# Two pairs of heads share five attention items in the second mixer

### What does this kernel compute?

```python
def forgetting_mixer(h, w_in, b_f, w_out):
    proj = h @ w_in
    q, k, v = qkv[:, :, 0], qkv[:, :, 1], qkv[:, :, 2]
    log_f = jax.nn.log_sigmoid(proj[..., 3 * ATTN_WIDTH:] + b_f)
    c = lax.cumsum(log_f, axis=1)

    def block(args):
        qi, ci, n = args
        s = jnp.einsum('bihd,bjhd->bhij', qi, k) * scale
        s = s + ci[..., None] - ck[:, :, None, :]
        qpos = n * FOX_Q_BLOCK + jnp.arange(FOX_Q_BLOCK)
        s = jnp.where(key_pos[None, :] <= qpos[:, None], s, NEG_INF)
        p = jax.nn.softmax(s, axis=-1)
        return jnp.einsum('bhij,bjhd->bihd', p, vf)
    o = lax.map(block, (qb, cqb, jnp.arange(nq)))
    return o @ w_out
...
```

### What was edited?

Two pairs of heads, even and odd, now share five items: (even: blocks 0 and 2), (even: 3), (even: 1 and odd: 1), (odd: 0 and 2), (odd: 3), so that the eight pairs make 20 items and every item has 512 columns. The turned half of the middle item that belongs to the odd pair is kept in a new tile, `B_PT2`, copied by an instruction of its own, and its value products run with the next item. The first 15 items run through to their last values by themselves, spread over steps 0 to 69; the last five are spread over steps 66 to 86 with an empty tick behind their first scores. Loads and masks of the bias move to the places that fit the new items.

```diff
-            segs = [[(0, 0), (2, P)], [(1, 0)], [(3, 0)]] if p < SHARED else [[(qb, 0)] for qb in range(TB)]
-            B_LIST += [(p, s, i, i == len(segs) - 1) for i, s in enumerate(segs)]
+        for even in range(0, DT, 2):
+            odd = even + 1
+            B_LIST += [([(even, 0, 0), (even, 2, P)], even, None, [(even, 0, 0, 0), (even, 2, 0, P)]),
+                       ([(even, 3, 0)], None, None, [(even, 3, 0, 0)]),
+                       ([(even, 1, 0), (odd, 1, 2 * P)], None, even, [(even, 1, 0, 0)]),
+                       ([(odd, 0, 0), (odd, 2, P)], odd, None, [(odd, 1, 1, 0), (odd, 0, 0, 0), (odd, 2, 0, P)]),
+                       ([(odd, 3, 0)], None, odd, [(odd, 3, 0, 0)])]
+        B_STEPS, B_ITEMS, DUO = 88, len(B_LIST), 5
         def fetches(i):
+            duo, j = divmod(i, DUO)
+            return [entry for entry, there in ((("gate", 2 * duo + 2), j == 3), (("mask", 2 * duo + 2), j == 4),
+                                               (("gate", 2 * duo + 1), j == 0 and duo), (("mask", 2 * duo + 1), j == 1 and duo))
+                    if there and entry[1] < DT]
+        def kept_apart(n):
+            return n % DUO == 2
         def forget_ticks(lo, hi):
             ticks = []
-            for i in range(lo, hi):
+            for i in range(lo, hi + 3):
                 ticks.append([entry for entry, there in (
-                    (("norm", i - 1), 1 <= i <= B_ITEMS), (("scores", i), i < B_ITEMS),
-                    (("values", i - 3), 3 <= i), (("turned", i - 2, 0), 2 <= i < B_ITEMS + 2)) if there]
-                             + (fetches(i) if i < B_ITEMS else []))
-                if i == 0:
+                    (("norm", i - 1), lo < i <= hi), (("scores", i), i < hi),
+                    (("values", i - 3), lo + 3 <= i), (("turned", i - 2, 0), lo + 2 <= i < hi + 2)) if there]
+                             + (fetches(i) if i < hi else []))
+                if i == lo:
                     ticks.append([])
-                if 2 <= i < B_ITEMS + 2:
+                if lo + 2 <= i < hi + 2:
                     ticks.append([("turned", i - 2, 1)])
-        place_b(forget_ticks(0, B_FIRST[6]), 0, 64)
-        place_b(forget_ticks(B_FIRST[6], B_ITEMS + 3), 66, 86)
+        place_b(forget_ticks(0, 3 * DUO), 0, 69)
+        place_b(forget_ticks(3 * DUO, B_ITEMS), 66, 86)
...
                 elif kind == "values":
-                    for qb, c in segs:
+                    for p, qb, apart, c in products:
+                        turned_tile = B_PT2 if apart else B_PT
...
                     w = b_width(segs)
+                    if kept_apart(n):
+                        w = w // 2
+                        nc.scalar.activation(B_PT2[:, 1, :], PS[:, T_BANK, w:2 * w], ACT.Copy)
                     nc.scalar.activation(B_PT[:, 1, 0:w], PS[:, T_BANK, 0:w], ACT.Copy).then_inc(pt_copied, 1)
...
+                    if kept_apart(n):
+                        w = w // 2
+                        nc.vector.tensor_copy(B_PT2[:, 0, :], PS[:, T_BANK, w:2 * w])
                     nc.vector.tensor_copy(B_PT[:, 0, 0:w], PS[:, T_BANK, 0:w]).then_inc(pt_copied, 1)
```

More of the change, by code:

```diff
@@ L156, in program @@
         B_PT = a("B_PT", [P, 2, T])
+        B_PT2 = a("B_PT2", [P, 2, T // 2])
         B_CB = a("B_CB", [P, 4, T])
@@ L420, in program @@
         LO_ORDER = [0, 1, 2, 3, 6, 7, 8, 4, 5, 9, 10, 11]
-        SHARED = 6
         B_LIST = []
-        for p in range(DT):
-            segs = [[(0, 0), (2, P)], [(1, 0)], [(3, 0)]] if p < SHARED else [[(qb, 0)] for qb in range(TB)]
-            B_LIST += [(p, s, i, i == len(segs) - 1) for i, s in enumerate(segs)]
[L426 to L432, removed]
+        for even in range(0, DT, 2):
[6 more added lines that the diff above has]
+        B_STEPS, B_ITEMS, DUO = 88, len(B_LIST), 5
         def fetches(i):
[L436 to L439, removed]
+            duo, j = divmod(i, DUO)
+            return [entry for entry, there in ((("gate", 2 * duo + 2), j == 3), (("mask", 2 * duo + 2), j == 4),
+                                               (("gate", 2 * duo + 1), j == 0 and duo), (("mask", 2 * duo + 1), j == 1 and duo))
+                    if there and entry[1] < DT]
         def b_width(segs):
-            return sum(P * (qb + 1) for qb, _ in segs)
+            return sum(P * (qb + 1) for _, qb, _ in segs)
+        def kept_apart(n):
+            return n % DUO == 2
         B_SPOT = {}
@@ L1006, in forget @@
                 kind, n = entry[0], entry[1]
-                p, segs, first, last = b_item(n)
+                segs, opens_pair, _, products = B_LIST[n]
                 if kind == "scores":
-                    pe.wait_ge(qk_low, 4 * (p // 2) + 3 + p % 2)
+                    last_pair = segs[-1][0]
+                    pe.wait_ge(qk_low, 4 * (last_pair // 2) + 3 + last_pair % 2)
                     if n:
@@ L1013, in forget @@
                         pe.wait_ge(nc_ready, 1)
-                    tile = p % 4
-                    for qb, c in segs:
+                    for p, qb, c in segs:
+                        tile = p % 4
                         for i, (queries, keys) in enumerate(((B_QH, B_KH), (B_QH, B_KL), (B_QL, B_KH))):
@@ L1033, in forget @@
                     pe.wait_ge(pt_copied, B_FROM + 2 * n + 2)
[L1034 to L1038, removed]
+                    if opens_pair is not None:
+                        pe.wait_ge(v_ready, 28 + 4 * (opens_pair // 4))
+                        if opens_pair:
+                            pe.wait_ge(x_lo, 32 + opens_pair)
+                    for p, qb, apart, c in products:
+                        turned_tile = B_PT2 if apart else B_PT
                         for j in range(qb + 1):
@@ L1042, in forget @@
                                 mm = pe.matmul(PS[HD * h:HD * h + HD, O_BANK, qb * P:(qb + 1) * P],
-                                               B_V[:, p // 4, j, col:col + HD], B_PT[:, h, c + j * P:c + (j + 1) * P],
+                                               B_V[:, p // 4, j, col:col + HD], turned_tile[:, h, c + j * P:c + (j + 1) * P],
                                                start=j == 0, stop=j == qb)
@@ L1578, in forget @@
                     return
-                p, segs, first, last = b_item(n)
+                segs, _, p, _ = B_LIST[n]
                 if kind == "scores":
@@ L1582, in forget @@
                         act.wait_ge(nm_ready, B_FROM + 2 * n + h + 1)
-                        for i, (qb, c) in enumerate(segs):
+                        for i, (_, qb, c) in enumerate(segs):
                             tile = B_P[:, n % 3, h, c:c + P * (qb + 1)]
@@ L1592, in forget @@
                     w = b_width(segs)
+                    if kept_apart(n):
+                        w = w // 2
+                        nc.scalar.activation(B_PT2[:, 1, :], PS[:, T_BANK, w:2 * w], ACT.Copy)
                     nc.scalar.activation(B_PT[:, 1, 0:w], PS[:, T_BANK, 0:w], ACT.Copy).then_inc(pt_copied, 1)
-                elif kind == "values" and last:
+                elif kind == "values" and p is not None:
                     act.wait_ge(pv_done, A_ITEM0[6] + n + 1)
@@ L1609, in _ @@
                 entries = sorted(B_SPOT.get(g, ()), key=values_first) + late
-                late = [entry for entry in entries if entry in (("scores", B_FIRST[7] - 1), ("scores", B_ITEMS - 1)) and entry not in late]
+                late = [entry for entry in entries if entry in (("scores", B_ITEMS - 1),) and entry not in late]
                 for entry in entries:
@@ L2027, in _ @@
                         for h in range(2):
-                            for i, (qb, c) in enumerate(b_item(n)[1]):
+                            for i, (_, qb, c) in enumerate(B_LIST[n][0]):
                                 w = P * (qb + 1)
@@ L2457, in forget @@
                     return
-                p, segs, first, last = b_item(n)
+                segs, _, closed, _ = B_LIST[n]
                 if kind == "norm":
@@ L2464, in forget @@
                     dve.wait_ge(s_done, n + 1)
-                    dve.wait_ge(dg_ready, 2 * p + 2)
+                    dve.wait_ge(dg_ready, 2 * segs[-1][0] + 2)
                     ttr = nc.vector.tensor_tensor_reduce
                     for h in range(2):
-                        slot, bank = 2 * (p % 2) + h, S_BANK + h
-                        for i, (qb, c) in enumerate(segs):
-                            mx = B_MX[:, n % 2, h, i, :]
+                        bank = S_BANK + h
+                        for i, (p, qb, c) in enumerate(segs):
+                            slot, mx = 2 * (p % 2) + h, B_MX[:, n % 2, h, i, :]
                             if qb:
@@ L2483, in forget @@
                             dve.wait_ge(even_done, A_ITEM0[6] + n + 1)
-                        for i, (qb, _) in enumerate(segs):
+                        for i, (_, qb, _) in enumerate(segs):
                             mx = B_MX[:, n % 2, h, i, :]
@@ L2495, in forget @@
```

(6 more changed lines are left out.)

### What did one profiled run look like?

One profiled execution on the slowest core, in us unless ns is written; L12 is line 12 of the kernel. 1 busy time (PEld: TensorE's weight loads), 2 busy tenths in 40 slices (PEclk: granted clock), 3 DMA queues, 4 the chain that ended last, 5 costly groups with the idle time before them and its releaser, 6 DMA issues.

```text
span 2171.3 us, 27585 instructions
## 1 busy us (share of the span) xinstructions
PE 2160.9 (100%) x10792; PEld 1773.8 (82%) x10792; DVE 1222.6 (56%) x2106; ACT 857.6 (39%) x1455; POOL 437.7 (20%) x307
## 2 busy tenths in 40 slices
PE   9999999999999999999999999999999999999998
PEld 7788887888888888887777888888887888888887
DVE  5655557667644443266567544423698966555443
ACT  5334324436333232234444323222469564434432
POOL 3532233352401010133335101002300001110100
PEclk9999999999999999999999999999999999999999
DMA  5222223222233333332222233333333332322322
GB/s 172 78 69 78 82 79 118 83 69 76 90 97 97 97 97 97 97 117 88 79 78 86 91 97 97 98 97 97 97 102 112 98 102 88 93 77 82 94 78 88
DMA packets 87902, 201.51 MB, mean 93 GB/s; under 512 B 7736, under 2 KB 46904, under 8 KB 87776
## 3 DMA queue, kind: packets, MB, share of 16 engines
q1 hardware_dynamic: 83184, 189.62, 28.3%
q10 hardware_dynamic: 4592, 10.13, 1.5%
HBM read 197.54 MB, written 2.18 MB: 92 GB/s over the span
## 4 chain that ended last, share of the span: by engine, by line
PE 93%; DVE 4%; ACT 1%; issue 1%; POOL 1%; DMA 0%; SPq 0%; ACTq 0%; DVEq 0%; POOLq 0%
PE PS L630 52%; PE PS L696 6%; PE PS L698 5%; PE PS L697 5%; PE PS L721 2%; PE PS L722 2%; PE PS L723 2%; PE PS L779 1%; PE PS L769 1%; PE PS L793 1%; PE PS L1042 1%; PE PS L1030 1%; PE PS L1019 1%; PE PS L1106 1%; DVE WL L2076 1%
## 5 line engine op out<-in xcount | busy, mean ns | idle before, releaser
L2076 DVE TENSOR_TENSOR WL<-WR,WH 128x1024 fp32r<-128x1024 f32 x353 | 460.6, 1315 | 657.8 <-ACT WH L1356 657.3
L1356 ACT ACTIVATE WH<-WR 128x1024 fp32r<-128x1024 f32 x353 | 368.9, 1057 | 561.3 <-DMA WR<-in_ws 544.8
L630 PE MATMUL PS<-XH,WH 128*128 128x512 f32 x1040 | 406.9, 391 | 0.0
L630 PE MATMUL PS<-XL,WH 128*128 128x512 f32 x1040 | 404.7, 389 | 0.0
L630 PE MATMUL PS<-XH,WL 128*128 128x512 f32 x1040 | 404.7, 389 | 0.0
L630 PEld LDWEIGHTS PS<-XH,WH 128*128 128x128 f32 x1040 | 195.2, 188 | 43.0 <-issue 2.6
L630 PEld LDWEIGHTS PS<-XH,WL 128*128 128x128 f32 x1040 | 195.2, 188 | 40.7
L630 PEld LDWEIGHTS PS<-XL,WH 128*128 128x128 f32 x1040 | 195.3, 188 | 40.6 <-issue 0.7
L696 PE MATMUL PS<-XH,WH 128*128 128x512 f32 x544 | 220.7, 406 | 0.0
L698 PE MATMUL PS<-XH,WL 128*128 128x512 f32 x544 | 212.9, 391 | 0.0
L697 PE MATMUL PS<-XL,WH 128*128 128x512 f32 x544 | 212.1, 390 | 0.0
(11 more groups left out here) (388 smaller groups left out, 3795.1 us busy)
## 6 DMA issues: line engine op xcount, KB each, us to landing
WR<-in_ws SPq DMA_DIRECT2D x281, 512.0 KB, 3.5
WR<-in_ws SPq DMA_DIRECT2D x144, 256.0 KB, 3.3
B_CB<-gates ACTq DMA_DIRECT2D x8, 512.0 KB, 4.1
A_WB<-weight_rows_out ACTq DMA_DIRECT2D x24, 128.0 KB, 3.2
XTOK<-in_x SPq DMA_DIRECT2D x4, 512.0 KB, 5.9
out<-OUT SPq DMA_DIRECT2D x8, 256.0 KB, 2.0
R_D<-in_decay ACTq DMA_DIRECT2D x4, 256.0 KB, 2.6
GAIN<-in_post ACTq DMA_DIRECT2D x1, 512.0 KB, 4.9
```

Of the source, the lines that this page charges most:

```text
L630: mm = pe.matmul(PS[:, bank + o, :], l, r, start=first and kk == 0 and i == 0, stop=last and kk == 1 and i == 2)
L1356: nc.scalar.activation(WH[:, s, :], WR[:, s, :], ACT.Copy).then_inc(hi_ready, 1)
L2076: tt(WL[:, s, :], WR[:, s, :], WH[:, s, :].bitcast(F32), ALU.subtract).then_inc(lo_ready, 1)
```

### How fast was the old version?

| | before |
|---|---|
| runs (us) | 2175.18, 2173.26, 2173.2 |
| profiled execution: time, span (us) | 2173.4, 2171.3 |
| TensorE busy (us, share) | 2160.9, 100% |
| VectorE busy | 1222.6, 56% |
| ScalarE busy | 857.6, 39% |
| GpSimd busy | 437.7, 20% |
| chain that ended last | PE 93%, DVE 4%, ACT 1%, POOL 1% |
| second mixer's attention, first scores to last values (us) | 974.46 to 1157.03 |

### Faster or slower?

About level: a run takes 0.24% more time than it did.

The changed kernel takes 2179.25 us (median of 11 runs, 2176.85 to 2180.91) against 2173.4 us before (11 runs, 2172.95 to 2175.18). The ratio is 1.0024, with a 95% interval from 1.0016 to 1.0032. It is slower by 5.85 us, and the time lies outside the range that was given.

A forecast was written before the change was run, and what follows sets the result against it. TensorE was taken as the bound, busy for 2160.9 of 2171.3 us. Fewer starts and a new wait summed to 2173.3 - 2.0 + 1.3 = 2172.6 us, range 2170.6 to 2174.8 us.

The forecast's parts named there:

- TensorE is the bound and only shorter pieces or new waits can move the end: Second mixer's attention: TensorE, busy 2160.9 of 2171.3 us, moves the end only by shorter pieces or new waits for VectorE.
- Six starts fewer, with a little given back at the break: TensorE, 26 items become 20: 6 x 0.45 = 2.7 us saved, about 0.6 us given back before the last five, leaving 2.
- A wait of 1.3 us for the residual addition behind item 18: Steps 73 to 76: VectorE copies, masks, then adds, 4.5 us, against TensorE's need about 3.2 us on; some 1.3 us wait.
- One new collision: Only item 18, now in step 73, was said to collide, ahead of that step's residual addition on VectorE; some 1.3 us.
- The strongest way to slower: Steps 70 to 76: VectorE a whole item late through the last pair's mask, TensorE loses 6 us, 2177.7 us.
- the rival explanation: Experiments' rival B: sharing itself lengthens VectorE's and ScalarE's part of an item, so waits stay or return, 2176 us or more.

### Why was the prediction wrong?

The main cause: the new steps put attention items of VectorE and ScalarE ahead of work that TensorE needed a few steps later, and TensorE, which had not waited once in this mixer before, waited five times, 6.1 us in all (1.56, 2.13, 0.32, 1.16 and 0.94 us). 3.7 us of that stand in the first fifteen items. Moving only the start of those items by two steps took both waits away and the time from 2179.25 to 2174.07 us, 5.2 of the 5.85 us that the change had cost. The account closes: 6.1 us of waits less 2.1 us of shorter products and starts, and some 2 us by which the median lies above the profiled execution, make 6 us.

- **TensorE is the bound and only shorter pieces or new waits can move the end: right for the profiled execution.** It grew by 3.6 us, and the mixer's stretch by 4.0 us, at a clock of 1.00, while every engine was busy for less. A lower clock is a third way, as the last point below shows.
- **Six starts fewer, with a little given back at the break, are worth 2.0 us: right in the sum.** The stretch is 4.0 us longer with 6.1 us of waits, so the rest of it is 2.1 us shorter. With both early waits and the mask's wait removed, 1.2 us of waits were left and the kernel took 0.7 us less than before (2172.79 against 2173.48 us): 1.9 us. What each kind of start and the break are worth was not measured apart, but for one: 24 value products in one run took 1.46 us, where 16 and 8 had taken 1.61 us.
- **A wait of 1.3 us for the residual addition behind item 18: right in kind, 0.94 us in size.** A copy, then a mask, then the addition, as the prediction read the order. The copy and the mask took 0.6 and 2.1 us, where 0.7 and 2.5 us had been put down. Without the break, item 18 came a step later, the addition ran ahead of its copy and mask, and TensorE no longer waited for it.
- **"One new collision": the step that failed.** The prediction followed one queue in one place and took the others for free because their engines were not the bound. It did not go through the places where the attention shares a queue with the preparation of q, k and the weights. The first scores of the third pair of heads (item 5) moved to step 18; before, they stood in step 20. k for them ends its projection in step 15 and has to pass VectorE, ScalarE and VectorE again. In step 55 the scores of item 14 came ahead of both halves of q on VectorE, and a weight between the halves, so that the copy of a turned item in step 57 was caught behind the second half on ScalarE. VectorE is busy for 56% of the span, but what counts is where an entry stands in its queue.
- **The strongest way to slower, 2177.7 us through a late item at the mask that GpSimd builds for the last pair, 6 us: it came, at a fifth of that size.** Loading that mask among the first fifteen items instead took away one wait, 1.16 us, and left 2177.56 us. The 6 us had no working, and 2173.3 - 2.0 + 6 is 2177.3 us; that the profiled execution, 2177.04 us, comes near it is luck.
- **No word on the clock: a missing term of about 2 us.** Runs of the changed kernel at a mean clock of 1.000 took 2176.85 to 2177.5 us, the others 2178.15 to 2180.91 us. With the last pair's mask moved, which keeps the wait of 2.13 us, the trace shows the granted clock at half for about 3.4 us behind that wait, a loss of 1.7 us; without a break between the items the same follows an idle 2.50 us. With the early waits gone, and 1.2 us the longest left, the profiled execution had a mean clock of 1.000 and the runs spread over 1.6 us instead of 4.1 us. The Trainium skill says in TensorE: Matmul & The Clock Gate, HAM oscillation, that waits for data can throttle the engine again, so that the work behind them starts slow; the two traces agree (down to 0.54 and 0.50 in stretches of 2 us, 0.50 being the lower level, 1.2 GHz), though the waits in its example are longer than these. In the profiled execution of the changed kernel itself the same wait of 2.13 us was followed by a clock of 1.00, so the loss does not come each time. That its slower runs lost their time just there is inferred from their mean clocks, and no trace shows one of them; the slowest, 3.9 us above the profiled execution, lost more than one such 1.7 us.

That the sharing of items costs more on VectorE and ScalarE was the rival explanation. It falls: with the shared items kept and two placements moved (the first items and the last pair's mask), the kernel takes 2172.79 us, no longer than before.

### What carries over to other kernels?

Where one engine is full and the others serve it in order, a change of schedule is priced by its queues: for each product that needs something from another engine, list what that queue now holds ahead of it, at every step that moved, and not only at the one that looks tight. Entries of an engine with half its time free can stop the full one when they stand between two short pieces that are needed soon; moving them a step or two can be worth more than the work saved. Where traces show the matrix engine's clock falling behind a wait, add what the clock costs to the wait: here 1.7 us on top of 2.13 us, in one of two traced executions.

### What did the runs show of the hardware?

The granted clock fell to half behind idle times of 2.13 us (0.61 and 0.54 in two stretches of 2 us, with the last pair's mask moved) and of 2.50 us (0.69 and 0.50, without the break). TensorE had been busy for 87 us before the first and for 11 us before the second without a wait. Each time about 1.7 us were lost before the clock was whole again. Behind the same 2.13 us in the profiled execution of the changed kernel it stayed at 1.00, and so it did in both executions behind the wait of 1.56 us.
